# Gathering the rows of two expert tables with two indirect DMAs per step instead of one

**Trace summary.** The page is one execution under the profiler, slowest core; times in us unless marked ns, Lnnn a source line. Parts: engine busy times, 40 slices in busy tenths (PEclk is TensorE's granted clock), DMA queues, the critical chain, the costliest instruction groups (busy, mean ns, idle before and its releaser), DMA issues.

```text
span 310.6 us, 2559 instructions; the slowest of 8 cores (306.4 to 310.6 us)
## 1 busy us (share of the span) xinstructions
PE 203.0 (65%) x849; PEld 82.5 (27%) x849; DVE 173.4 (56%) x445; ACT 48.9 (16%) x142; POOL 79.6 (26%) x82
## 2 busy tenths in 40 slices
PE   7699999998797165457507546615746546666571
PEld 7487448686564111001001110101110101001010
DVE  3581001822195987455798755698764546454534
ACT  2242002730113210000221000202100000000020
POOL 1000301300007126232304833411843333330000
PEclk9689999999999659755556965555975575555555
DMA  6998989998946999999999999999999999999911
GB/s 179 310 343 276 303 272 378 261 389 313 318 135 185 309 342 381 281 328 345 335 342 339 337 339 341 341 334 329 339 335 331 351 341 345 325 345 331 341 62 34
DMA packets 13341, 94.46 MB, mean 304 GB/s; under 512 B 1552, under 2 KB 2192, under 8 KB 3728
## 3 DMA queue, kind: packets, MB, share of 16 engines
q0 software_dynamic: 9216, 67.11, 64.1%
q1 hardware_dynamic: 4032, 27.05, 26.8%
q10 hardware_dynamic: 80, 0.13, 0.1%
HBM read 94.03 MB, written 0.26 MB: 304 GB/s over the span
## 4 chain that ended last, share of the span: by engine, by line
DMA 44%; PE 29%; DVE 11%; issue 7%; POOL 6%; ACT 1%; SPq 1%; POOLq 0%
DMA w_place<-in_experts,expert 41%; PE psum L410 7%; POOL w_place L1034 6%; PE psum L417 6%; PE psum L612 6%; DMA w_place<-in_w_in 3%; PE psum L544 2%; PE psum L455 2%; PE psum L583 1%; DVE diag L952 1%; DVE o_place L881 1%; PE psum L561 1%; DVE o_place L906 1%; DVE o_place L904 1%; DVE key_of L907 1%
## 5 line engine op out<-in xcount | busy, mean ns | idle before, releaser
L612 PE MATMUL psum<-w_place,diag 128*64 128x512 f32 x256 | 109.4, 959 | 88.0 <-DVE diag L952 87.9
L1034 POOL DMA_INDIRECT w_place<-in_experts,expert x64 | 72.0, 1125 | 150.2 <-PE psum L612 109.2
L943 DVE SCALAR_TENSOR_TENSOR o_place<-w_place,x 128x1024 f32<-128x1024 f32 x64 | 78.3, 1223 | 50.4 <-DMA w_place<-in_experts,expert 50.3
L612 PEld LDWEIGHTS psum<-w_place,diag 128*64 128x64 f32 x256 | 17.2, 186 | 178.9 <-DVE diag L952 178.9
L705 ACT ACTIVATE active<-hidden 128x1 f32<-128x1 f32 x64 | 13.0, 203 | 157.8 <-DVE o_place L943 157.8
L952 DVE TENSOR_SCALAR diag<-const,active,gate 128x64 f32<-128x64 f32 x64 | 27.2, 425 | 17.4 <-ACT active L705 17.4
L410 PE MATMUL psum<-w_place,x_place 128*128 128x256 f32 (+1 forms) x80 | 22.0, 435 | 0.2 <-DMA w_place<-in_w_in 0.2
L417 PE MATMUL psum<-x_place,w_place 128*128 128x128 f32 (+1 forms) x80 | 19.7, 403 | 0.0
L410 PEld LDWEIGHTS psum<-w_place,x_place 128*128 128x128 f32 x80 | 16.4, 210 | 5.0 <-DMA w_place<-in_w_in 0.6
L583 PE MATMUL psum<-q_place,o_place 128*64 128x256 f32 x128 | 14.3, 380 | 0.4 <-ACT o_place L622 0.4
L417 PEld LDWEIGHTS psum<-x_place,w_place 128*128 128x128 f32 x80 | 11.4, 191 | 7.3 <-issue 7.3
(11 more groups left out here) (136 smaller groups left out, 159.9 us busy)
## 6 DMA issues: line engine op xcount, KB each, us to landing
q_place<-in_wq SPq DMA_DIRECT2D x4, 2048.0 KB, 37.4
o_place<-in_w_out SPq DMA_DIRECT2D x1, 4096.0 KB, 45.9
w_place<-in_w_in SPq DMA_DIRECT2D x1, 3072.0 KB, 23.4
w_place<-in_w_in SPq DMA_DIRECT2D x2, 1536.0 KB, 33.1
q_place<-in_x_rolled SPq DMA_DIRECT2D x4, 512.0 KB, 9.2
w_place<-in_w_in SPq DMA_DIRECT2D x2, 1024.0 KB, 12.5
x_place<-in_keys SPq DMA_DIRECT2D x1, 1024.0 KB, 5.8
w_place<-in_experts,expert POOLq DMA_INDIRECT x64, 20.3
```

Source lines behind the costliest of these rows:

```text
L612: last = nc.tensor.matmul(y_ps[CHUNK * half:CHUNK * (half + 1), :], diag[:, s % DIAGS, :], ring[:, s % RING, D + half * 512:D + (half + 1) ...
L943: nc.vector.scalar_tensor_tensor(out=products[:, s % 2, :], in0=ring[:, s % RING, 0:D], scalar=1.0, in1=x1[:, :], op0=ALU.mult, op1=ALU.mu ...
L1034: nc.gpsimd.indirect_dma_start(out=ring[:, s % RING, :], out_offset=None, in_=experts, in_offset=bass.IndirectOffsetOnAxis(ap=expert[:, s: ...
```

**Starting point.**

| what | value |
| --- | --- |
| time, median of 3 runs | 316.56 us (316.5 to 318.09) |
| profiled execution: span of the slowest core (core 4) | 310.6 us |
| spans of the 8 cores | 306.4 to 310.6 us |
| busy share PE / DVE / ACT / POOL | 65% / 56% / 16% / 26% |
| HBM read, mean over the span | 94.03 MB, 304 GB/s |
| gathers in the DMA queue q0 | 67.11 MB, 64.1% of the 16 engines' span |

**Reference program.**

```python
q = (xt @ w_q).reshape(n_tok, PEER_HEADS, 2, D_SUBKEY)
sc = jnp.einsum('thzd,hznd->thzn', q, sub_keys).astype(jnp.float32)
top_v, top_i = lax.top_k(sc, PEER_TOPK)
...
best_s, pos = lax.top_k(cand_s, PEER_TOPK)
e_idx = jnp.take_along_axis(cand_i, pos, axis=-1)
gate = jax.nn.softmax(best_s, axis=-1).astype(x.dtype)
...
hidden = jnp.einsum('pd,pkd->pk', xb, expert_u[idx])
act = jax.nn.gelu(hidden.astype(jnp.float32), approximate=False).astype(xb.dtype)
return jnp.einsum('pk,pkd->pd', g * act, expert_v[idx])
```

**Patch.** The joined table is given as two tables, `expert_u` and `expert_v`, each with rows of 4 KB. Each step has two indirect DMAs with the same indices, U then V, into the two halves of the slot; each has a ring of semaphores of its own. VectorE waits for the U rows, TensorE also for the V rows.

```diff
-        gathered = [sem(f"gathered{s}") for s in range(RING)]
+        u_gathered = [sem(f"u_gathered{s}") for s in range(RING)]
+        v_gathered = [sem(f"v_gathered{s}") for s in range(RING)]
...
             for s in range(STEPS):
                 pe.wait_ge(diag_done, s + 1)
+                pe.wait_ge(v_gathered[s % RING], 16 * (s // RING + 1))
                 for half in range(2):
...
             def dot(s):
-                dve.wait_ge(gathered[s % RING], 16 * (s // RING + 1))
+                dve.wait_ge(u_gathered[s % RING], 16 * (s // RING + 1))
...
                 if s >= RING:
                     pool.wait_ge(y_done, s - RING + 1)
                 nc.gpsimd.indirect_dma_start(
-                    out=ring[:, s % RING, :], out_offset=None, in_=experts,
+                    out=ring[:, s % RING, 0:D], out_offset=None, in_=expert_u,
                     in_offset=bass.IndirectOffsetOnAxis(ap=expert[:, s:s + 1], axis=0))\
-                    .then_inc(gathered[s % RING], 16)
+                    .then_inc(u_gathered[s % RING], 16)
+                nc.gpsimd.indirect_dma_start(
+                    out=ring[:, s % RING, D:2 * D], out_offset=None, in_=expert_v,
+                    in_offset=bass.IndirectOffsetOnAxis(ap=expert[:, s:s + 1], axis=0))\
+                    .then_inc(v_gathered[s % RING], 16)
...
-    experts = np.concatenate([a["expert_u"][0], a["expert_v"][0]], axis=1)
```

More of the change, by code:

```diff
@@ L125, in layer_program @@
 def layer_program(nc, consts, params, x_rolled, w_in, rel_table, key_mask, sgu_w, sgu_ln, w_out, ln1, ln2,
-                  wq, keys, experts, out):
+                  wq, keys, expert_u, expert_v, out):
     with ExitStack() as ctx:
@@ L1097 @@
         "ln1": np.stack([a["ln1_g"][0], a["ln1_b"][0]]), "ln2": np.stack([a["ln2_g"][0], a["ln2_b"][0]]),
-        "wq": wq, "keys": keys, "experts": experts,
+        "wq": wq, "keys": keys, "expert_u": a["expert_u"][0], "expert_v": a["expert_v"][0],
     }
@@ L1127 @@
     names = ("consts", "params", "x_rolled", "w_in", "rel_table", "key_mask", "sgu_w", "sgu_ln",
-             "w_out", "ln1", "ln2", "wq", "keys", "experts")
+             "w_out", "ln1", "ln2", "wq", "keys", "expert_u", "expert_v")
     nc = bacc.Bacc("TRN2", target_bir_lowering=False, num_devices=1)
```

**Predicted.** The prediction took the DMA engines to bound the expert stage at 3.1 us per step. From 316.6 us, +5 for packets and -1.5 for the shorter tail gave about 320 us, range 314.7 to 330.

**Outcome.** The kernel now needs 6.3% more time.

The changed kernel takes 342.91 us in the median of 6 runs (334.8 to 354.64), the kernel before 317.32 us (315.17 to 326.08). The ratio is 1.063, interval 1.056 to 1.069: slower by about 20 us.

A forecast was written before the change was run, and what follows sets the result against it.

The forecast's parts named there:

- What bounds the stage: Expert stage, first gather to last landing: DMA engines, busy throughout 180 to 200 us at 339 GB/s, 3.1 us per step.
- The packets' price: Gather queue: 9 more packets per engine and step, at most about 23 us, a quarter taken as likeliest, +5 us.
- The shorter tail: End of the expert stage: last dot, gelu and diagonal run under the V transfer, -1.5 us.
- The step that failed: Gather queue after a route: refills no faster than it drains, but with several steps outstanding should not run dry.
- GpSimd's doubled issue time: GpSimd in the expert stage: issuing doubles from 72 us to about 144 of 206 us.
- the 3.46 us per step: GpSimd's two gathers beside a busy VectorE, 1.43 and 0.30 us each, against 3.1 us for the step's data.
- The way to the other side: Gather packets limited by HBM cost nothing, only the shorter tail is left: 315 us; faster by over 0.5% given 0.22.

**Why the prediction was wrong: the queue of gathers ran dry, which the sum had at nothing.**

The main cause of the slowdown is the second indirect DMA instruction per step on GpSimd, whatever it moves: on the slowest core it leaves the DMA engines idle for 18.9 us more, where smaller packets cost 9.4 us. The kernel before with an extra gather of 16 rows of 4 bytes per step, which adds a few small packets and nearly no bytes, was 7.2% slower (333.3 us against 310.9, fastest against fastest), and the change is 6.3% slower. Beside the doubled stream of such instructions waits for semaphores, between TensorE, ScalarE and VectorE and of VectorE for its own last result, are answered late on cores 4 to 7; the routing calls that bring the next experts and stand before the dots take longer; the ring of 8 slots drains; and the DMA engines stand idle.

What bounds the stage: the prediction said the DMA engines, 3.1 us per step. This is right for the kernel before (idle for only 4 to 6 us in a stage of 203) and no longer holds for the slowest core after, where the idle time is 23.2 us. Of it, 10.8 us lie between 120 and 140 us, behind the second routing call, 2.0 between 180 and 200 and 5.5 between 240 and 250, behind the third and the fourth.

The sum, on core 7 before and after (308.3 to 333.0 us, +24.7): the gathers begin 1.7 us earlier, the stage from the first to the last packet is 27.6 us longer, and what follows the last packet is 1.1 us shorter. Of the 27.6 us, 9.4 are packets and 18.9 idle time (0.7 us overlap).

- The packets' price was put at a quarter of an upper bound of 23 us, +5 us. It was +9.4 us here, and 5 to 12 us by core. The step had the right mechanism and gave about half of the size. A packet of 4 KB takes a mean of 198 to 205 ns, two of them 396 to 410, against 386 to 388 for one of 8 KB.
- The shorter tail, dot and diagonal of the last step running under its V rows, was put at -1.5 us. It was -1.1 us.
- The step that failed is that the queue of gathers, with several steps outstanding, would not run dry. It counted GpSimd's doubled issue time (145 us measured, 144 forecast) against the data of a step and found that it fits. It priced the time after a routing call with the 3.46 us per step that the rows showed, and took the routing calls' own length as fixed. They weren't: on core 7 the second one started 30.0 us after the first instead of 19.1, the third and fourth took 13.4 and 16.7 us instead of 6.9. Behind these calls lies nearly all of the 18.9 us of idle time that the sum had at zero.
- The way to the other side, packets that cost nothing and a shorter tail (315 us), did not come: the packets cost 9.4 us. That the kernel would be slower was forecast rightly, but from the packets alone, which made the smaller part of it.

How much of it is the first burst: with the tiny gather in the first 8 steps alone the kernel was 3.5% slower, with it in all later steps 2.5%. In the first burst no dot has been made yet, so that a late routing call frees no slot until all 8 are drained: 9 us more of GpSimd's issuing (8 times 0.85 and 0.27 us) became 14.6 us more of idle DMA engines on core 7. A sign of it stood in the trace of the kernel before: on core 7 VectorE waited 8.96 us for scores in the first burst of 8 gathers, where core 4 waited 3.57 us. It cost nothing then, as 8 full slots of 3.1 us covered it.

What is shown and what is not: that the waits are late beside back-to-back indirect DMA instructions and not beside as much GpSimd compute is shown by the gap between the first two routing calls, on cores 4 to 7 14 to 15 us with a compute operation behind each gather against 14 to 33 us with tiny gathers. With the changed kernel's gathers held back during the routing calls, these took 6.9 us again on all cores, but the hold itself drained the queue, and the kernel took 347.0 us against 310.3 of the kernel before; so no run here shows the change without late waits and without a hold. Why the waits are late, and why on cores 4 to 7 only, is not shown. The trace of core 7 after also holds fewer records of semaphore updates than that of core 3 (2,672 against 3,403), and with compute in place of the tiny gather both the late waits and the missing records are absent (2,441 against 2,444). With the gathers held back records are missing too (2,452 against 3,406), though the routing calls have their ordinary length. So the recording itself may have a part in it; no run here takes it away.

Cores 0 to 3 lose 6 to 20 us in the changed kernel and 0 to 4 us with the tiny gather, so that most of their loss comes with the 4 KB packets. Their packets take 5 to 12 us more. Their idle time is 2 to 10 us longer, and part of that is no lack of gathers: after the last one is issued it is 3.3 to 6.7 us, against 1.0 to 2.0 us before, because the 16 DMA engines finish apart. Why they do is not shown. On core 0 another 4 us lie behind the fourth routing call, which had its ordinary 6.9 us: GpSimd waited 10.5 us there for a slot and came back when only 8 of the 16 DMA engines were busy. How the rest divides is open.

**What to carry to other kernels.**

An indirect DMA costs GpSimd 0.94 us for 1 MB and 0.85 us for 64 bytes when VectorE is quiet, with a pause of 0.27 behind it; join what shares an index, and count the instructions before the bytes. Judge a ring by what happens when it fills for the first time and when its consumer pauses, on the slowest core, not by the mean of its steady part: a wait of 9 us that costs nothing in front of 25 us of queued data is the first place where a longer burst will show. A hold that protects the consumer from the issuer has to leave more data queued than it lasts: 13 us of data in front of a hold of 14.3 us left the DMA engines dry.

**What the runs showed of the hardware.**

- Two gathers of 64 rows per step, each into one half of the partitions, ran at 220 GB/s with all 16 DMA engines busy, one of 128 rows at 339.
- A GpSimd operation with two SBUF inputs (1,071 ns) stretched VectorE's tensor_scalar of 128 x 64 from 425 to 1,450 ns; with two indirect DMAs per step instead its mean was 487 ns. An indirect DMA of 128 rows took 0.94 us beside a quiet VectorE and often 1.46 us, at most 1.99 us, beside a busy one, in the kernel before as after.
- On core 7 a wait of VectorE for TensorE took 19.9 us beside 16 back-to-back indirect DMA instructions, and 22.3 us where 8 of them were of 64 bytes; the same wait was 8.96 us beside 8 of them in the kernel before, and 5.57 us beside 16 on core 3. Waits as long as on core 7 were seen on cores 4 to 7 alone.
- With rows of 4 KB instead of 8 KB the 16 DMA engines finished apart: 3 us before the last packet 1 to 6 of them were busy on cores 0 to 3, before 15 or more.
